# A hybrid attention and RWKV block on eight cores: reordering the steps around a block inversion

### What is the reference?

```python
p = layer_norm(h, ln_in_g, ln_in_b) @ w_in
# A: index scores, top-k, attention over the chosen keys
kv = (rms_norm(c_kv, kv_norm_g) @ w_ukv)                  # keys and values
rel = relu(einsum('bqhd,bsd->bqhs', q_idx, k_idx))
score = einsum('bqhs,bqh->bqs', rel, w_idx)               # "index sums"
_, sel = top_k(where(visible, score, -inf), topk)         # topk = 132
att = softmax(q @ k[sel] * scale - slopes * dist) @ v[sel]
# B: S <- S * w_t + (S a_t) b_t + v_t k_t ;  y_t = S r_t  (per head, 64 x 64)
h = layer_norm(ALPHA * h + concat([att, y]) @ w_out, ln1_g, ln1_b)
h = layer_norm(ALPHA * h + conv_ffn(h), ln2_g, ln2_b)
```

### Which lines change?

Only the list of steps changes. All pieces of work stay as they were. The first three pieces of the inversion (9 columns) stand right behind `qp`, the others among the first pairs' steps; the eight index products and their sums and `sskv` stand behind the inversion; `kp` and `vp` leave the inversion's stretch and stand between the second and the third round of the top-k; that whole list is merged with the recurrence, where before six rounds stood alone ahead of it.

```diff
-EARLY_TOP = 6
...
-    steps += [("kvar",), ("widx",), ("qi",), ("invb",), ("sskv",), ("inv0", 0)] + projections("v3") + [("inv0", 1)]
-    steps += all_of("ix", HEADS) + [("qp",)]
+    steps += [("kvar",), ("widx",), ("qi",), ("invb",), ("inv0", 0)] + projections("v3") + [("inv0", 1), ("qp",)]
     inversion = [("inv", n) for n in range(len(INV_PIECES))]
     first_pairs = stage(0) + stage(1) + solve(0) + turn(0) + stage(2) + [("bo",), ("br",)]
-    steps += merged(merged(first_pairs, all_of("kp") + all_of("vp", 3)), inversion)
+    steps += inversion[:3] + merged(first_pairs, inversion[3:]) + all_of("ix", HEADS) + [("sskv",)]
     rwkv = solve(1) + merged(turn(1) + stage(3), solve(2))
     rwkv += merged(turn(2) + stage(4), solve(3)) + merged(turn(3), solve(4)) + turn(4)
-    return steps + TOP[:EARLY_TOP] + merged(rwkv, TOP[EARLY_TOP:] + attention())
+    return steps + merged(rwkv, TOP[:2] + all_of("kp") + all_of("vp", 3) + TOP[2:] + attention())
```

### Where does the old version spend its time?

The page is one execution under the profiler, slowest core; times in us unless marked ns, Lnnn a source line. Parts: engine busy times, 40 slices in busy tenths (PEclk is TensorE's granted clock), DMA queues, the critical chain, the costliest instruction groups (busy, mean ns, idle before and its releaser), DMA issues.

```text
span 389.3 us, 7671 instructions; the slowest of 8 cores (379.1 to 389.3 us)
## 1 busy us (share of the span) xinstructions
PE 326.1 (84%) x3186; PEld 229.4 (59%) x3186; DVE 208.8 (54%) x368; ACT 126.1 (32%) x233; POOL 81.9 (21%) x150
## 2 busy tenths in 40 slices
PE   0148999997889998999259799997988899999991
PEld 0138999883279884867257588886835333344330
DVE  2899521389982289398989865452133204040303
ACT  1565255693052435443111446342300001211100
POOL 5779522005301088860000000000000100000001
PEclk9999999998989998699755599999589899999997
DMA  7952833001951400790597000699607979999001
GB/s 193 261 136 59 221 93 95 2 0 46 240 122 29 112 26 15 227 314 4 125 264 195 0 3 3 195 301 341 249 2 223 330 233 316 303 341 355 6 0 27
DMA packets 41238, 58.47 MB, mean 150 GB/s; under 512 B 13518, under 2 KB 27619, under 8 KB 41205
## 3 DMA queue, kind: packets, MB, share of 16 engines
q1 hardware_dynamic: 40565, 56.29, 48.3%
q10 hardware_dynamic: 640, 1.71, 1.8%
HBM read 56.13 MB, written 1.33 MB: 148 GB/s over the span
## 4 chain that ended last, share of the span: by engine, by line
PE 42%; issue 24%; DVE 21%; DMA 4%; POOL 3%; ACT 3%; POOLq 0%; DVEq 0%; SPq 0%
PE slot L1612 32%; PE slot L1733 3%; DVE SC L1307 3%; DMA xin<-x_rows 3%; DVE m L1304 3%; PE slot L1695 2%; DVE Xi L1400 2%; DVE ptmp L1398 2%; POOL h_tok L752 2%; PE slot L1820 2%; DMA w_raw<-w_in 2%; PE slot L1608 2%; DVE csig L1315 1%; POOL mv L741 1%; DVE TOK L1428 1%
## 5 line engine op out<-in xcount | busy, mean ns | idle before, releaser
L1612 PE MATMUL slot<-hT_hi,w_hi 128*128 128x264 f32 x176 | 52.5, 298 | 0.0
L1612 PE MATMUL slot<-hT_lo,w_hi 128*128 128x264 f32 x176 | 51.5, 293 | 0.0
L1612 PE MATMUL slot<-hT_hi,w_lo 128*128 128x264 f32 x176 | 51.5, 292 | 0.0
L872 POOL TENSOR_TENSOR row_rstd<-row_var,mhalf 128x2 f32<-128x2 f32 (+1 forms) x2 | 2.1, 1066 | 208.8 <-DVE row_var L1540 208.8
L1612 PEld LDWEIGHTS slot<-hT_hi,w_hi 128*128 128x128 f32 x176 | 34.7, 197 | 0.8 <-ACT csig L935 0.4
L1612 PEld LDWEIGHTS slot<-hT_lo,w_hi 128*128 128x128 f32 x176 | 34.8, 198 | 0.0
L1612 PEld LDWEIGHTS slot<-hT_hi,w_lo 128*128 128x128 f32 x176 | 34.7, 197 | 0.0
L1612 PE MATMUL slot<-TOK,N 32*32 32x64 f32 x352 | 20.4, 266 | 10.8 <-DMA N<-blocks_out 6.4
L1645 PE MATMUL slot<-ident,h_tok 128*128 128x128 f32 (+1 forms) x32 | 7.2, 406 | 25.2 <-POOL h_tok L752 25.2
L1612 PEld LDWEIGHTS slot<-TOK,N 32*32 32x32 f32 x352 | 17.2, 139 | 12.3 <-DMA N<-blocks_out 6.6
L500 DVE TENSOR_TENSOR w_lo<-w_raw,w_hi 128x1024 fp32r<-128x1024 f32 x9 | 13.3, 1480 | 17.7 <-ACT w_hi L897 17.6
(11 more groups left out here) (361 smaller groups left out, 742.3 us busy)
## 6 DMA issues: line engine op xcount, KB each, us to landing
w_raw<-w_in SPq DMA_DIRECT2D x11, 512.0 KB, 6.3
raw_keys<-w_ffn_up SPq DMA_DIRECT2D x9, 512.0 KB, 9.1
raw_keys<-w_ffn_down SPq DMA_DIRECT2D x7, 512.0 KB, 10.9
raw_parts<-w_ffn_up SPq DMA_DIRECT2D x6, 384.0 KB, 11.8
w_raw<-w_in SPq DMA_DIRECT2D x8, 256.0 KB, 2.9
w_raw<-w_out SPq DMA_DIRECT2D x4, 512.0 KB, 7.1
raw_parts<-w_out SPq DMA_DIRECT2D x4, 512.0 KB, 11.7
raw_pair<-w_ffn_up SPq DMA_DIRECT2D x4, 512.0 KB, 15.9
```

What stands on the lines that cost most here:

```text
L1612: last = pe.matmul(dst, a, b, start=n == 0, stop=n == len(pairs) - 1)
```

### How long did it take before?

| | before |
|---|---|
| time, median of 3 | 393.99 us |
| the profiled execution: its time; span of its slowest core | 391.03 us; 389.3 us |
| spans of the 8 cores | 379.1 to 389.3 us |
| granted TensorE clock, mean of the 8 cores' range | 0.906 to 0.918 |
| busy, of the span: PE, DVE, ACT, POOL | 84%, 54%, 32%, 21% |
| chain of work that ended last: PE, issue, DVE, DMA | 42%, 24%, 21%, 4% |

### What was expected?

DVE was taken to bound the kernel until the top-k's end at 219 us, PE afterwards. Idle time 3.5 us plus evictions 3.3 us minus 9 us of PE work gave about -2 us: 392.0 us, 80% range 386.5 to 398.5.

### Faster or slower?

The kernel now needs 3.9% more time.

| | before | after |
|---|---|---|
| time, median | 394.27 us (4 runs, 393.21 to 395.45) | 409.65 us (4 runs, 407.11 to 412.05) |
| ratio, 95% interval | 1 | 1.0389 [1.0322, 1.0456] |
| the profiled execution: its time; span of its slowest core | 391.03 us; 389.3 us | 410.54 us; 408.8 us |
| spans of the 8 cores | 379.1 to 389.3 us | 379.8 to 408.8 us |
| busy, of the span: PE, DVE | 84%, 54% | 84%, 52% |

What follows compares the result with a forecast made beforehand.

Steps and rivals of the forecast that it cites:

- The inversion begins at once, and the wait of 5.7 us goes.: Head of the inversion: DVE begins its columns at about 145.7 instead of 156 us, without idling for PE's first product.
- The claim that GpSimd would be the last to finish it: End of the inversion: POOL's columns end at about 173.5 us, DVE's near 169; the inversion ends 10.5 us earlier.
- VectorE finishes the index sums and the norm 36 us after the inversion's begin.: Behind the inversion: DVE, begun at about 145.7 us, is through sums and norm near 182 us.
- The chain from that product on needs 16 us as before.: Pair 1's chain from u0 to qg: 16 us as before, ending at about 197 us.
- In this chain VectorE idles for 9 to 10 us.: Chain u0 to qg: DVE, with two top rounds and three evictions, idles 9 to 10 us against 6.5 before.
- Behind the top-k TensorE has about 9 us less to do.: After the top-k's end: PE saves about 9 us, from dummy matmuls (2.93), a wait (2.41) and pair 3's preparation.
- If it goes the other way: projections at half clock hold up the chain, VectorE starves for 15 us, 399 us.: Pair 1's chain: kp and vp ahead of kx and qg each delay it 2 to 3 us; slower overall had 0.36.

### Why was the prediction wrong?

It forecast 392.0 us, a gain of 2; the kernel takes 409.65, 15 us more than the kernel before. The outcome has two causes. First, every core ends the top-k 8 to 17 us later after the inversion's begin (81.4 to 88.9 us instead of 72 to 73.5), because VectorE walks its list in order and now waits in pair 1's chain (the inverted blocks' first products and the first steps of pair 1's turn) without rounds of its own to do. Second, on three of the eight cores TensorE then runs the last pair's turn at half clock for 27 to 41 us, which turns a gain of up to 9 us into a loss of 4 to 9. The slowest core of the kernel after needs 15.3 us more for the first stretch and 4.2 us more for the second than the slowest core of the kernel before; it also begins the inversion 2.3 us later and is 2.3 us quicker at the end; together 19.5 us, the difference of the two slowest spans (408.8 and 389.3 us). Of the 15.3 us the prediction had allowed for 7; the 4.2 us stand where it had a gain of 9. So most of the miss on the slowest core, 13 us, lies in the second stretch, and 8 us in the first.

- *The inversion begins at once, and the wait of 5.7 us goes.* Right. On the slowest core it runs from 149 to 173.4 us without a wait, and the waits for the first product are gone. The claim that GpSimd would be the last to finish it was wrong: GpSimd's last update starts at 171.1 us, VectorE's at 173.2.
- *VectorE finishes the index sums and the norm 36 us after the inversion's begin.* Mis-sized: 39 us on five cores and 44 on the other three. On these three TensorE makes the index products, now behind the inversion, at half clock, and on the slowest core the eight sums took 9.7 instead of 6.35 us. The first product with the inverted blocks, forecast 36 us after the inversion's begin, started 37 us after it on the fastest core and 42 on the slowest, and it had waited for TensorE's own products and not for the blocks.
- *The chain from that product on needs 16 us as before.* It took 16.0 us on the fastest core and 18.5 on the slowest, but the match is luck: before, those were 16 us at half clock without the keys' and values' projections, and on the fastest core after they are 16 us at full clock with 8.2 us of these projections in between.
- *In this chain VectorE idles for 9 to 10 us.* About right: 8.5 and 11.2 us on the fastest and the slowest core. From the first to the last top-k operation it takes 42 to 45 us, as forecast (44), where before it took 31.7; of the 13 us more on the slowest core some 10 are waits (11.2 us against 0.85). But the cause was put on the keys' and values' projections standing in the chain. With these alone moved out of it, ahead of the chain, the kernel took 418.3 us (411.5 to 427.4), and VectorE waited 15.2 us at once: what the kernel before had, and this one lacks, are six rounds of top-k ahead of the chain. With both the six rounds and the projections put ahead of the chain, the time was 401.8 us, ratio 1.0146 [0.9995, 1.0298], and the top-k ended 77 to 82 us after the inversion's begin; without the six rounds it was 87 to 92.
- *Behind the top-k TensorE has about 9 us less to do.* This is the step that failed. The size is about right where the clock holds: 54.1 and 54.7 us on two cores, against 62 to 63 before. On three cores it took 67 to 72. The prediction took TensorE's clock behind the top-k as before, and it summed one core's time, though the kernel's time is that of the worst of eight. With the feed-forward weights' loads held back, so that they don't run beside the recurrence, the same stretch took 54.1 to 54.8 us on all eight cores of the one execution that was traced, with no pause and no fall of the clock in the last pairs' turns. So the falls went with the loads, which otherwise move 300 GB/s and more for some 20 us (from 260 to 280 us on the slowest core). How the loads bring them about is not shown.
- *TensorE's pauses.* About 3 us ahead of each of the three long stretches TensorE pauses for 0.5 to 1 us, and the profile names no releaser. A late load of TensorE's own instructions fits all that the traces show: each of the 21 such pauses of 0.4 us and more in the kernels before and after ends 1.0 to 1.5 us behind the end of a 16,384-byte instruction load, they stand at places about 256 matmuls and weight loads apart, and with the weights' loads held back there is none. The Trainium skill, page "Runtime: NRT & Kernel Launch", section "Instruction fetch mechanics", says that each engine's sequencer streams its instructions block by block through a DMA queue of its own, and that the cost is mostly hidden. This case's trace agrees that they come by DMA (one such load, 0.02 MB, between 265 and 275 us on the slowest core, among 2.96 MB of weights); the cost isn't hidden where TensorE pauses for 0.4 to 2.6 us. That the pause makes the clock fall is not shown: other kernels of this case, with other orders of the steps or with dummy matmuls, had cores that fell for 20 to 31 us without a pause, and cores that paused for up to 1 us without a fall.
- *Why such a fall was cheap before.* It was there on every core, 10 to 14 us long, but behind a pause in one of the recurrence's last products; the large matmuls of the output projection came right behind it. After the change it begins up to 39 us ahead of them, and with small matmuls in between (most of 66x66, 64x64 and smaller) the clock stayed low until the projection, although TensorE was busy for 10.00 of 10 us. The Trainium skill, page "TensorE: Matmul & The Clock Gate", section "Part 1: The HAM clock gate", says that the array is throttled by default and that activity releases the throttle. The stretches of 10 us with a granted clock of 0.50 and TensorE busy for 10.00 us disagree, if activity is read as busy time in the profile; the measurement decides.
- *If it goes the other way: projections at half clock hold up the chain, VectorE starves for 15 us, 399 us.* The direction came true and the mechanism in part (a part of these projections ran at half clock on the slowest core, and VectorE's waits were 11.2 us); the size was missed by 10 us, mostly for want of the falls of the clock.
- The half clock of 24 us around the top-k's end, which all cores show after the change, costs the top-k nothing: on the slowest core VectorE has no wait in the last 28 us of it, and with dummy matmuls that keep the clock full there, the top-k ended 84 to 90 us after the inversion's begin, no sooner. The kernel with them took 417.7 us, and what the full clock gives back behind the top-k can't be told there from what the dummies cost.

What stays open: how the weights' loads bring the clock down, why only some cores fall, and whether dummies in the last turns help (402.2 us, and 61.6 to 62.4 us for the stretch on all cores) because they keep the clock or because the pauses vanish with them.

### What carries over to other kernels?

When engines walk one merged list in order, an engine that has little of its own to do within a latency chain waits there; give it enough of its own work ahead of the chain, here the six rounds, before moving anything else. Read the span and clock of every core, not the slowest one's alone: a change that is neutral on the fastest core (379.8 us, 379.1 before) cost 15 us through the spread. Where large weight loads run beside a phase of many small matmuls, look for half clock and for pauses without a releaser, and try the loads held back.

### What did the runs show of the hardware that was not expected?

- TensorE stayed at half clock for up to 41 us while it was busy all the time, mostly with matmuls of 66x66, 64x64 and smaller; 12 dummies of 128x128 among them (slowest core) didn't bring the clock back. It came back within 2 us of the output projection's first matmul: 0.3 and 0.4 us before it on two cores, 1.8 us behind it on the third.
- Every pause of TensorE of 0.4 us and more without a releaser (21 in the last part of the recurrence, kernels before and after) ended 1.0 to 1.5 us behind the end of a 16,384-byte load of instructions; with the weights' loads held back (2 to 3 GB/s of DMA traffic in place of 300 and more) there was none.
- Holding the weights' loads made the eight cores agree within 0.7 us in a stretch where they had differed by 17.8 (54.1 to 71.9 us).
- A higher clock bought nothing where VectorE was the bound: with dummies and full clock from 200 to 265 us the top-k ended 84 to 90 us after the inversion's begin, without them and with 24 us of half clock there 81 to 89 us.
